# One tile's decay per mixer step, key products last on VectorE, and the retention's decay moved into the rotary tables: a hybrid retention/HGRN2 decoder layer on eight cores

## The chip, the cores and the metric

The kernel runs on the 8 cores of one Trainium2 chip. Each core does the same program on its own data: 2048 prompt tokens of one sequence and 128 sample tokens. The metric is the device time in microseconds of the slowest core.

## The reference, cut to what matters

One decoder layer: RMSNorm, a combined input projection into retention (rq, rk, rv, rg) and HGRN2 (hq, hf, hi, hg) columns, two linear recurrences in chunked form, a per-head RMSNorm and a gate behind each, an output projection, and a squared-ReLU MLP.

```python
rq = rotary(rq, pos)
rk = rotary(rk, pos) * (RET_DK ** -0.5)
log_gamma = log(1 - 2 ** (-5 - arange(4)))               # one decay per retention head
o_r, s_ret_new = chunk_gla(rq, rk, rv, log_gamma, s_ret)
o_r = head_rmsnorm(o_r, ret_norm_w) * silu(rg)           # x * rsqrt(mean(x*x) + 1e-6) * w

f = lb_h + (1 - lb_h) * sigmoid(hf)
o_h, s_hg_new = chunk_gla(silu(hq) * HG_DK ** -0.5, 1 - f, hi, log(f), s_hg)
o_h = head_rmsnorm(o_h, hgrn_norm_w) * silu(hg)
x = x + concat(o_r, o_h) @ w_out
x = x + square(relu(rmsnorm(x) @ w_up)) @ w_down
```

## The kernel before, in words

A core's 2176 tokens are 17 tiles of 128: tiles 0 to 15 are the prompt, tile 16 the samples. The program has two stages. The mixer projects each tile and runs both recurrences; it is written as steps s = 2 to 16, and step s projects tile s while it runs the recurrences of tile j = s - 2. The feed-forward stage then takes the tiles in blocks of three, with the recurrences of the samples woven in. The order on each engine is written out by hand, with one semaphore for each kind of result; there is no scheduler.

In the mixer, TensorE's order of a step is a list of eight projection units with the small products of tile j between them: transposes of the rotated q and k (`qk_transposes`, L776 and L778), of the decayed HGRN2 key (`kt_transposes`, L786), the score products (`scores_ret` L794, `scores_hg` L802), state updates, outputs, and products of a tile of ones with the squares of the outputs, which sum them over the head dimension (`sums_ret` L851 and L852, `sums_hg` L858). The gate and forget columns are projected for two tiles at once, the forget ones in even steps. For the retention the decay of a query row is left out of the scores and of the output; so the epsilon of its norm is not one number but differs by row and head, and L852 adds it as a second product, of ones with the small table `epsr`.

ScalarE loads its function tables twice in every step, once for the gates and once for logarithms and exponentials. For the HGRN2 decay it takes the logarithm of f (`log_f`, into B2), VectorE sums it along time (`scan`, L1272, into B3), ScalarE takes the exponentials of the sum and of its negative (`exp_f`), and VectorE multiplies: `kt_qt` writes the decayed key (L1281) and query (L1286) to pair buffers ktP and qtP. A forget or query column unit holds two heads of two tiles, so both halves of a pair are needed before either tile's scores. ScalarE also squares x for the RMSNorm of tile s + 3 (`square_x`, L1540, then two tiny instructions), after which VectorE writes the normed row (`normed`, hbf, L1167), casts states, copies transposes (`copy_hT`), and makes the reciprocal roots of the head norms (`rstd_ret`, `rstd_hg`).

VectorE's `rotary(i, 0)` and `rotary(i, 1)` multiply the projected q and k by cosine and sine into rt (L1252, L1253); GpSimd combines them (L620, L621) into qrot and ktm. GpSimd also decays the states (Sr L637, Sh L642), multiplies outputs by their norms (`normed_ret` L648, `normed_hg` L654), and issues, in steps up to 10, two transfers each that stage weights. `copy_qkT` (L1183) brings the transposed q and k from PSUM to SBUF, where L794 reads them.

Of the kernel before, what the change touches and what calls it, by code (L numbers as in the profile page):

```python
# [15 lines left out]
NT = 17  # L16
# [55 lines left out]
def build_nc():  # L72
# [22 lines left out]
    epsr_d = din("epsr", [2, 2, 512], BF16)  # L95
# [3 lines left out]
    gtab_d = din("gtab", [128, 2, 2, 4])  # L99
# [13 lines left out]
    with ExitStack() as ctx:  # L113
# [6 lines left out]
        gtab = A("gtab", [2, 2, 4], F32)  # L120
        masks = A("masks", [4, 128], BF16)
        nwT = A("nwT", [2], F32)
        epsr = A("epsr", [2, 512], BF16)
# [145 lines left out]
        d_gt = sem("d_gt")  # L269

# [105 lines left out]
        NCST = 4  # L376
# [47 lines left out]
        def _(sp):  # L424
# [28 lines left out]
            load_cs(0)  # L453
            for n in range(6, 10):
                load_win(n)
            load_x_mixer(2)
            load_consts(((gtab, gtab_d),), d_gt)
# [6 lines left out]
            sp.wait_ge(g_pad, 3)  # L464
            load_consts(((nwT, nwT_d), (masks, masks_d), (epsr[0:2], epsr_d), (rowm, rowm_d)), d_cst)
# [126 lines left out]
        def _(g):  # L592
# [11 lines left out]
            for tile in (epsr, ktz[0], ktz[1]):  # L604
                g.memset(tile, 0.0).then_inc(g_pad, 1)
# [50 lines left out]

            rotated_q(0)
            rotated_q(1)
            rotated_k(0)
            rotated_k(1)  # L660
            g.wait_ge(d_gt, 16)
# [3 lines left out]
            for s in range(2, 18):  # L665
                j = s - 2
                decayed_ret(j)
                decayed_hg(j, 0)
                if s < NT:
                    rotated_q(s)  # L670
                normed_ret(j)
                if s < NT:
                    rotated_k(s)
                decayed_hg(j, 1)
                normed_hg(j)
                stage(2 * j)
                stage(2 * j + 1)
# [49 lines left out]
        def _(pe):  # L727
# [69 lines left out]
            def scores_hg(j):  # L797
                pe.wait_ge(v_qtT, j + 1)
                pe.wait_ge(v_ktT, j + 1)
# [189 lines left out]
            def sample_sums(s):  # L989

                pe.wait_ge(v_us, 8 * s + 8)
                pe.wait_ge(a_sqs, s + 1)
                sq = (sqr if s < 2 else sqh)[:, 0:256]
                mm = pe.matmul(ps[7][:, 0:256], lhsT=ones, rhs=sq, start=True, stop=s >= 2)
                if s < 2:
                    mm = pe.matmul(ps[7][:, 0:256], lhsT=ones, rhs=epsr[:, 1, 256 * s:256 * s + 256], start=False, stop=True)
                mm.then_inc(p_sss, 1)
# [156 lines left out]
        def _(v):  # L1154
# [172 lines left out]
            v.wait_ge(g_pad, 3)  # L1327
            for s in range(2, 17):
# [195 lines left out]
        def _(a):  # L1524
# [94 lines left out]
            def rstd_ret(j):  # L1619
# [4 lines left out]
                a.activation(out=rsr, in_=ps[T1 if j < 16 else 7], func=AF.Ln, scale=1.0 / 128).then_inc(a_lr, 1)  # L1624
# [61 lines left out]
            for s in range(2, 17):  # L1686
# [40 lines left out]
                if s % 2 == 0 and s < 16:  # L1727
                    exp_f(s + 1)
# [20 lines left out]
            def rstd_sample(s):  # L1749

                a.wait_ge(p_sss, s + 1)
                if s < 2:
                    a.activation(out=rsr[:, 0:256], in_=ps[7][:, 0:256], func=AF.Ln, scale=1.0 / 128.0).then_inc(a_ls, 1)
                else:
                    a.activation(out=rsr[:, 0:256], in_=ps[7][:, 0:256], func=AF.Ln, scale=1.0 / 128.0, bias=epst).then_inc(a_ls, 1)
# [50 lines left out]
            rstd_ret(15)  # L1806
# [57 lines left out]
def _consts():  # L1864
# [30 lines left out]
    for j in range(16):  # L1895
# [7 lines left out]
        "epsr": epsr,  # L1903
# [52 lines left out]
```

## Time and profile before

| | before |
|---|---|
| device time, median of 3 runs | 919.07 us (918.7 to 921.28) |
| the profiled execution's own time | 919.04 us |
| span of the profiled execution, slowest core | 917.2 us (the cores: 914.3 to 917.2) |
| TensorE busy | 863.2 us, 94% |
| VectorE, ScalarE, GpSimd busy | 434.3, 444.4, 296.9 us |
| chain that ended last, TensorE's share | 82% |

The span runs from the first to the last instruction of the slowest core; the device time holds a little more around it. Of the span, the mixer's steps 2 to 16 take from about 73 to 352 us. In the rows below, times are microseconds from the span's start.

### The profile page before, as it was taken

Reading aid. Unit: us, or ns where it says so; the run is one execution under the profiler, and the core shown is the slowest. Engines: PE = TensorE matmul, PEld = TensorE weight load, DVE = VectorE, ACT = ScalarE, POOL = GpSimd, SP = SyncE. Lnnn points to the kernel's source line nnn. Section 1 sums busy time; section 2 is a strip of 40 time slices with the busy share of each in tenths; the row PEclk is TensorE's granted clock in tenths of the full one; section 3 lists DMA queues with packets and bytes.
Section 4 is the critical chain, followed back from the end, with each engine's and each line's share of the span. In section 5 each row is a group of like instructions: output and inputs, shape, how many; then the busy total and the mean of one; then the engine's idle time right before and its main releaser. Section 6 shows DMA issues by size and latency. Waiting matters only on the chain.

```text
span 917.2 us, 18221 instructions; the slowest of 8 cores (914.3 to 917.2 us)
## 1 busy us (share of the span) xinstructions
PE 863.2 (94%) x5986; PEld 520.3 (57%) x5986; DVE 434.3 (47%) x657; ACT 444.4 (48%) x818; POOL 296.9 (32%) x313
## 2 busy tenths in 40 slices
PE   2669999999999999899999999999999999999997
PEld 2336777667666774664456545654465445644763
DVE  3654776776767768421245132532266116721512
ACT  4655887887788765431236222631254114511421
POOL 2201655566546544331025200540055103610220
PEclk9979999999999999999999999999999999999999
DMA  8990699999995029575657975698459955885793
GB/s 262 331 303 24 88 130 138 133 131 128 130 144 79 1 81 320 199 243 194 229 192 256 314 249 189 228 326 304 152 200 302 312 193 183 284 289 180 220 319 132
DMA packets 36990, 186.04 MB, mean 203 GB/s; under 512 B 4514, under 2 KB 6818, under 8 KB 22436
## 3 DMA queue, kind: packets, MB, share of 16 engines
q1 hardware_dynamic: 32020, 166.01, 54.7%
q0 software_dynamic: 4880, 18.88, 17.3%
q8 instruction: 51, 0.84, 0.4%
q14 instruction: 39, 0.32, 0.1%
HBM read 185.92 MB, written 36.70 MB: 243 GB/s over the span
## 4 chain that ended last, share of the span: by engine, by line
PE 82%; ACT 6%; issue 4%; DMA 4%; DVE 2%; POOL 1%; SPq 0%; DVEq 0%; ACTq 0%; POOLq 0%
PE ps L1046 25%; PE ps L1094 23%; PE ps L747 11%; PE ps L757 7%; PE ps L942 5%; DMA wf<-w_in 3%; PE ps L1068 2%; DMA xt<-x 1%; PE ps L961 1%; POOL Sr L637 1%; ACT win L1553 1%; PE ps L917 1%; PE ps L986 1%; PE ps L1013 1%; PE ps L753 1%
## 5 line engine op out<-in xcount | busy, mean ns | idle before, releaser
L1046 PE MATMUL ps<-h2T,wring 128*128 128x384 bf16 (+1 forms) x1488 | 233.7, 317 | 0.0
L1094 PE MATMUL ps<-wring,aT 128*128 128x512 bf16 x960 | 212.3, 379 | 0.0
L718 POOL TENSOR_TENSOR aT<-rl 128x384 bf16<-128x384 f32 (+1 forms) x96 | 83.2, 867 | 363.6 <-ACT rl L1789 363.1
L1046 PEld LDWEIGHTS ps<-h2T,wring 128*128 128x128 bf16 x1488 | 144.3, 98 | 81.5
L1789 ACT ACTIVATE rl<-ps 128x384 f32<-128x384 f32 (+1 forms) x192 | 89.6, 473 | 143.1 <-PE ps L1046 138.4
L1094 PEld LDWEIGHTS ps<-wring,aT 128*128 128x128 bf16 x960 | 93.6, 98 | 110.2
L757 PE MATMUL ps<-win,ogT 128*128 128x512 bf16 x544 | 131.9, 389 | 13.0 <-ACT win L1553 13.0
L747 PE MATMUL ps<-ogT,win 128*128 128x256 bf16 x1024 | 124.8, 277 | 6.4 <-ACT win L1553 2.9
L1421 DVE TENSOR_TENSOR aT<-rl 128x384 bf16<-128x384 f32 (+1 forms) x96 | 61.4, 642 | 111.8 <-ACT rl L1789 111.0
L747 PEld LDWEIGHTS ps<-ogT,win 128*128 128x128 bf16 x1024 | 99.2, 99 | 24.4 <-issue 10.3
L757 PEld LDWEIGHTS ps<-win,ogT 128*128 128x128 bf16 x544 | 52.1, 100 | 70.1 <-issue 21.0
L1398 DVE TENSOR_TENSOR Xb<-Xb,ps 128x512 f32<-128x512 f32 x34 | 21.8, 683 | 104.5 <-PE ps L942 104.5
L1771 ACT ACTIVATE h<-Xb 128x1024 bf16<-128x1024 f32 x17 | 17.9, 1056 | 98.9 <-DVE Xb L1398 98.9
L1430 DVE TENSOR_TENSOR Xb<-Xb,ps 128x512 f32<-128x512 f32 x32 | 20.6, 684 | 92.8 <-PE ps L1094 70.5
L1780 ACT ACTIVATE h2T<-ps 128x1024 bf16<-128x1024 bf16 x17 | 17.4, 1022 | 74.7 <-PE ps L961 74.7
L942 PE MATMUL ps<-wout,ogT 128*128 128x512 bf16 x224 | 50.6, 379 | 0.0
L620 POOL TENSOR_TENSOR qrot<-rt,rt 128x256 bf16<-128x256 f32 x17 | 14.1, 829 | 89.4 <-DVE rt L1253 89.4
L637 POOL TENSOR_TENSOR Sr<-Sr,gtab 128x512 f32<-128x512 f32 x16 | 16.6, 1039 | 80.9 <-DVE Sr L1216 80.9
L642 POOL TENSOR_TENSOR Sh<-Sh,lastP 128x512 f32<-128x512 f32 x32 | 33.5, 1046 | 18.8 <-DVE Sh L1224 18.8
L1408 DVE SCALAR_TENSOR_TENSOR h<-Xb,ss,nffn 128x1024 bf16<-128x1024 f32 x17 | 22.2, 1306 | 33.0 <-ACT ss L1532 33.0
L942 PEld LDWEIGHTS ps<-wout,ogT 128*128 128x128 bf16 x224 | 21.7, 98 | 25.3
L1224 DVE TENSOR_TENSOR Sh<-Sh,ps 128x512 f32<-128x512 f32 x32 | 21.7, 678 | 15.0 <-PE ps L833 15.0
(176 smaller groups left out, 1157.6 us busy)
## 6 DMA issues: line engine op xcount, KB each, us to landing
wring<-wu_s SPq DMA_DIRECT2D x48, 1024.0 KB, 4.9
wring<-wd_s SPq DMA_DIRECT2D x48, 1024.0 KB, 9.1
wf<-w_in SPq DMA_DIRECT2D x16, 1024.0 KB, 11.8
xt<-x SPq DMA_DIRECT2D x17, 512.0 KB, 13.9
Xb<-x SPq DMA_DIRECT2D x17, 512.0 KB, 10.2
wu_s<-w_up POOLq DMA_DIRECT2D x8, 1024.0 KB, 24.8
wd_s<-w_down POOLq DMA_DIRECT2D x8, 1024.0 KB, 47.7
y<-Xb SPq DMA_DIRECT2D x16, 512.0 KB, 9.5
```

The lines of the kernel that those rows point to most:

```text
L637: g.tensor_tensor(out=Sr, in0=Sr, in1=bc_last(gtab[:, 0, 1, :], 128), op=ALU.mult).then_inc(g_Sr, 1)
L642: g.tensor_tensor(out=Sh, in0=Sh, in1=last.broadcast_to([128, 4, 128]), op=ALU.mult).then_inc(g_Sh, 1)
L718: g.tensor_tensor(out=aT[:, f, 0:n], in0=rl[m % 4][:, 0:n], in1=rl[m % 4][:, 0:n], op=ALU.mult).then_inc(g_aT, 1)
L747: mm = pe.matmul(ps[bank][:, 256 * k:256 * k + 256].rearrange("p (i t) -> p i t", i=2), lhsT=win[n][:, kc, h * 128:(h + 1) * 128], rhs=hT[ ...
L757: mm = pe.matmul(ps[bank], lhsT=hT[:, i, kc, :], rhs=win[n][:, kc, :], start=kc == 0, stop=kc == 7)
L942: mm = pe.matmul(ps[bank], lhsT=ogT[:, i, mc, :], rhs=wout[:, mc, half * 512:(half + 1) * 512], start=mc == 0, stop=mc == 7)
L1046: mm = pe.matmul(ps[bank][:, 0:n], lhsT=wup[w % NR][:, kc, (f % 4) * 128:(f % 4 + 1) * 128], rhs=h2T[:, kc, 0:n], start=kc == 0, stop=kc == 7)
L1094: mm = pe.matmul(ps[2 * l + half], lhsT=aT[:, 4 * q + f, l * 128:(l + 1) * 128], rhs=wdn[w % NR][:, f, half * 512:(half + 1) * 512], start ...
L1398: op = v.tensor_tensor(out=xh, in0=xh, in1=ps[OP_BANKS[l][half] if b == 0 else 6 + half], op=ALU.add)
L1408: v.scalar_tensor_tensor(out=h2[t % 2], in0=Xb[b % 2][:, l, :], scalar=ss2[:, t % 2, :], in1=nffn, op0=ALU.mult, op1=ALU.mult).then_inc(v_ ...
L1421: v.tensor_tensor(out=aT[:, f, 0:n], in0=rl[m % 4][:, 0:n], in1=rl[m % 4][:, 0:n], op=ALU.mult).then_inc(v_aT, 1)
L1789: a.activation(out=rl[m % 4][:, 0:n], in_=ps[up_bank(b, f)][:, 0:n], func=AF.Relu).then_inc(a_rl, 1)
```

## The change

- ScalarE and VectorE treat one tile's logarithm, scan and exponentials in each step. Before, an even step took the logarithms and exponentials of tiles s and s + 1, and `kt_qt` of the odd tile came in the odd step.
- On ScalarE the exponentials of the decay go behind the retention's norm: `rstd_ret` is split in two, its logarithm ahead of `square_hg`, its exponential behind.
- VectorE's step has rotary q, scan, rotary k behind the retention's gate, and `kt_qt` as its last entry, behind `normed`.
- The retention's decay of the query, one factor per row and head, is multiplied into a rotary table: GpSimd writes `qtab` for tile s + 1 at the end of step s, and `rotary(i, 0)` reads it. The norm's epsilon becomes one number, given as the bias of the logarithm, and the second product L852 and its table go.
- TensorE's waits for kt and qt are for the pair's second tile. At the start, gtab is loaded earlier.

```diff
+            def decayed_cs(i):
+                if i == 0:
+                    g.wait_ge(d_gt, 16)
+                g.wait_ge(d_cs[i // 2 % 2], 16 * (i // 4 + 1))
+                if i >= 1:
+                    g.wait_ge(v_rotq, i)
+                tab = cs[i // 2 % 2][:, :, i % 2, :].unsqueeze(2).broadcast_to([128, 2, 4, 64])
+                pw = gtab[:, 0 if i < 16 else 1, 2, :].unsqueeze(1).unsqueeze(3).broadcast_to([128, 2, 4, 64])
+                g.tensor_tensor(out=qtab, in0=tab, in1=pw, op=ALU.mult).then_inc(g_qtab, 1)
...
                 decayed_hg(j, 1)
                 normed_hg(j)
+                if s + 1 < NT:
+                    decayed_cs(s + 1)
                 stage(2 * j)
                 stage(2 * j + 1)
...
+            def pair_end(j):
+                return min(j // 2 * 2 + 2, NT)
...
-                pe.wait_ge(v_ktT, j + 1)
+                pe.wait_ge(v_ktT, pair_end(j))
...
-                pe.matmul(ps[T1], lhsT=ones, rhs=sqr, start=True, stop=False)
-                pe.matmul(ps[T1], lhsT=ones, rhs=epsr[:, 0 if j < 16 else 1, :],
-                          start=False, stop=True).then_inc(p_ssr, 1)
+                pe.matmul(ps[T1], lhsT=ones, rhs=sqr, start=True, stop=True).then_inc(p_ssr, 1)
...
+                if cb == 0:
+                    v.wait_ge(g_qtab, i + 1)
+                    pv = ps[bank].rearrange("p (h two d) -> p h two d", h=4, two=2)
+                    for k in range(2):
+                        op = v.tensor_tensor(out=rt[k].rearrange("p (h two) d -> p h two d", two=2), in0=pv,
+                                             in1=qtab[:, k].unsqueeze(2).broadcast_to([128, 4, 2, 64]), op=ALU.mult)
+                    op.then_inc(v_rotq, 1)
+                    return
...
                 gated_ret(j)
-                if first_half:
-                    scan(s)
-                    rotary(s, 0)
-                    kt_qt(s)
-                    rotary(s, 1)
-                    if s < 16:
-                        scan(s + 1)
-                else:
-                    kt_qt(s)
-                    rotary(s, 0)
-                    rotary(s, 1)
+                rotary(s, 0)
+                scan(s)
+                rotary(s, 1)
                 state_hg(j, 1)
                 values_ret(s)
                 gated_hg(j)
                 if s + 3 < NT:
                     normed(s + 3)
+                kt_qt(s)
...
                 cast_ret(j)
-                if s % 2 == 0:
-                    log_f(s)
+                log_f(s)
                 cast_hg(j, 0)
-                if s % 2 == 0 and s < 16:
-                    log_f(s + 1)
                 if 2 < s < NT - 2:
                     copy_hT(s + 2)
-                if s % 2 == 0:
-                    exp_f(s)
+                log_ret(j)
                 square_hg(j)
-                rstd_ret(j)
+                root_ret(j)
+                exp_f(s)
...
                 rstd_hg(j)
-                if s % 2 == 0 and s < 16:
-                    exp_f(s + 1)
```

VectorE in an even step, from the scan to the end of the step, as it stands before (B_0 and B_1 are the buffers of the even and the odd tile, hbf the normed row):

```order
L1272 SCALAR_TENSOR_TENSOR B_0_100<-scanm,B_0_81 128x512
L1252 TENSOR_TENSOR rt_96<-ps,cs_104 128x512
L1253 TENSOR_TENSOR rt_97<-ps,cs_104 128x512
L1281 SCALAR_TENSOR_TENSOR ktP_118<-B_0_94,B_0_100 128x512
L1286 SCALAR_TENSOR_TENSOR qtP_116<-B_0_102,B_0_81 128x512
L1252 TENSOR_TENSOR rt_98<-ps,cs_104 128x512
L1253 TENSOR_TENSOR rt_99<-ps,cs_104 128x512
L1272 SCALAR_TENSOR_TENSOR B_1_101<-scanm,B_1_115 128x512
L1224 TENSOR_TENSOR Sh<-Sh,ps 128x512
L1293 TENSOR_TENSOR vp_77<-ps,gtab 128x512
L1240 SCALAR_TENSOR_TENSOR t1h<-ps,nwT,gatehP_125 128x512
L1167 TENSOR_SCALAR hbf_93<-xt_91,ss_54 128x1024
```

and the same stretch of the changed kernel, with the next step's copy_qkT as its last row:

```order
L1266 TENSOR_TENSOR rt_96<-ps,qtab 128x512
L1266 TENSOR_TENSOR rt_97<-ps,qtab 128x512
L1293 SCALAR_TENSOR_TENSOR B_0_100<-scanm,B_0_81 128x512
L1273 TENSOR_TENSOR rt_98<-ps,cs_104 128x512
L1274 TENSOR_TENSOR rt_99<-ps,cs_104 128x512
L1236 TENSOR_TENSOR Sh<-Sh,ps 128x512
L1314 TENSOR_TENSOR vp_77<-ps,gtab 128x512
L1252 SCALAR_TENSOR_TENSOR t1h<-ps,nwT,gatehP_125 128x512
L1179 TENSOR_SCALAR hbf_93<-xt_91,ss_54 128x1024
L1302 SCALAR_TENSOR_TENSOR ktP_118<-B_0_94,B_0_100 128x512
L1307 SCALAR_TENSOR_TENSOR qtP_116<-B_0_102,B_0_81 128x512
L1195 COPY qkT<-ps 128x1024
```

The two products of ktP and qtP have moved from the middle of the step to its end, behind hbf and ahead of the next step's copy of qkT; the scan of the odd tile has left the even step.

ScalarE in an even step, from the retention's square to the square of x, before:

```order
L1611 ACTIVATE sqr<-ps 128x512
L1639 ACTIVATE Sbr<-Sr 128x512
L1586 ACTIVATE B_0_81<-B_0_94 128x512
L1648 ACTIVATE Sbh_108<-Sh 128x512
L1586 ACTIVATE B_1_115<-B_1_95 128x512
L1546 ACTIVATE ogT<-ps 128x1024
L1595 ACTIVATE lastP_120<-B_0_100 128x8
L1596 ACTIVATE B_0_81<-B_0_100 128x512
L1598 ACTIVATE B_0_100<-B_0_100 128x512
L1617 ACTIVATE sqh<-ps 128x512
L1624 ACTIVATE rsr<-ps 128x512
L1626 ACTIVATE rsr<-rsr 128x512
```

and now, in every step:

```order
L1625 ACTIVATE sqr<-ps 128x512
L1655 ACTIVATE Sbr<-Sr 128x512
L1600 ACTIVATE B_0_81<-B_0_94 128x512
L1664 ACTIVATE Sbh_108<-Sh 128x512
L1560 ACTIVATE ogT<-ps 128x1024
L1638 ACTIVATE rsr<-ps,epst 128x512
L1631 ACTIVATE sqh<-ps 128x512
L1642 ACTIVATE rsr<-rsr 128x512
L1609 ACTIVATE lastP_120<-B_0_100 128x8
L1610 ACTIVATE B_0_81<-B_0_100 128x512
L1612 ACTIVATE B_0_100<-B_0_100 128x512
L1554 ACTIVATE hbf_93,ss_54<-xt_91 128x1024
```

The three exponentials of the decay stand behind the norm's two instructions and the HGRN2 square, and ahead of the square of x.

GpSimd at the end of a step, in the changed kernel, from the key's rotation on:

```order
L619 TENSOR_TENSOR ktm_112<-rt_98,rt_99 128x4x64
L620 TENSOR_TENSOR ktm_112<-rt_99,rt_98 128x4x64
L652 TENSOR_TENSOR Sh<-Sh,lastP_120 128x512
L664 TENSOR_TENSOR ogT<-t1h,rsh 128x512
L631 TENSOR_TENSOR qtab<-cs_104,gtab 128x512
L608 DMA wu_s<-w_up 256x2048 x2
```

The row of qtab is new; what stands around it is as before.

## Rows read from the trace of the kernel before

**Rows 1.** Waits of TensorE, whole span: us in total, times, longest.

```profile
PE ps L858 <- ACT rsr L1624: 5.4, 8, 0.7
PE ps L917 <- DVE rt L1253: 0.6, 1, 0.6
```

**Rows 2.** TensorE in order of time: start, us, instruction, idle before it.

```profile
98.07 0.38 PE L794 MATMUL ps<-qkT 128*128 128x128 bf16 x4 [0.16 <-issue]
...
115.74 0.39 PE L794 MATMUL ps<-qkT 128*128 128x128 bf16 x4
...
181.09 0.38 PE L852 MATMUL ps<-epsr,ones 128*128 128x512 bf16 x1
181.31 0.22 PE L841 MATMUL ps<-ATh,vph 128*128 128x128 bf16 x1
...
189.82 0.39 PE L794 MATMUL ps<-qkT 128*128 128x128 bf16 x4
...
202.25 0.38 PE L858 MATMUL ps<-sqh,ones 128*128 128x512 bf16 x1 [0.70 <-ACT rsr L1624]
...
300.65 0.39 PE L794 MATMUL ps<-qkT 128*128 128x128 bf16 x4
...
351.67 1.89 PE L917 MATMUL ps<-wout,ogT 128*128 128x512 bf16 x8 [0.57 <-DVE rt L1253]
```

**Rows 3.** ScalarE in order of time, steps 7 and 8.

```profile
183.79 1.04 ACT L1540 ACTIVATE hbf<-xt 128x1024 bf16<-128x1024 f32 x1
...
186.32 0.63 ACT L1634 ACTIVATE rsh<-rsh 128x512 f32<-128x512 f32 x1
...
194.30 0.60 ACT L1567 ACTIVATE B<-ps 128x512 f32<-128x512 f32 x1 [1.60 <-PE ps L747]
...
196.21 0.60 ACT L1611 ACTIVATE sqr<-ps 128x512 bf16<-128x512 f32 x1
...
197.22 0.62 ACT L1586 ACTIVATE B<-B 128x512 f32<-128x512 f32 x1
...
198.78 1.01 ACT L1546 ACTIVATE ogT<-ps 128x1024 bf16<-128x1024 bf16 x1
199.68 0.21 ACT L1595 ACTIVATE lastP<-B 128x8 f32<-128x8 f32 x1
...
201.04 0.58 ACT L1617 ACTIVATE sqh<-ps 128x512 bf16<-128x512 f32 x1
```

**Rows 4.** VectorE in order of time, steps 4 and 6 to 8.

```profile
127.24 0.69 DVE L1281 SCALAR_TENSOR_TENSOR ktP<-B,B 128x512 bf16<-128x512 f32 x1 [0.83 <-ACT B L1598]
127.85 1.22 DVE L1286 SCALAR_TENSOR_TENSOR qtP<-B,B 128x512 bf16<-128x512 f32 x1
...
167.13 1.21 DVE L1272 TENSOR_TENSOR_SCAN B<-scanm,B 128x512 f32<-128x512 f32 x1
...
170.10 1.01 DVE L1167 TENSOR_SCALAR hbf<-xt,ss 128x1024 bf16<-128x1024 f32 x1
171.03 0.68 DVE L1183 COPY qkT<-ps 128x1024 bf16<-128x1024 bf16 x1
...
185.78 0.75 DVE L1167 TENSOR_SCALAR hbf<-xt,ss 128x1024 bf16<-128x1024 f32 x1 [0.38 <-ACT ss L1532]
...
197.05 0.75 DVE L1232 SCALAR_TENSOR_TENSOR t1r<-ps,nwT,gateP 128x512 f32<-128x512 f32 x1 [1.31 <-ACT sqr L1611]
```

**Rows 5.** GpSimd in order of time, steps 4 and 6 to 7.

```profile
127.30 1.21 POOL L621 TENSOR_TENSOR qrot<-rt,rt 128x256 bf16<-128x256 f32 x1
...
168.83 0.72 POOL L621 TENSOR_TENSOR ktm<-rt,rt 128x256 bf16<-128x256 f32 x1
169.51 1.05 POOL L642 TENSOR_TENSOR Sh<-Sh,lastP 128x512 f32<-128x512 f32 x1
170.52 1.71 POOL L654 TENSOR_TENSOR ogT<-t1h,rsh 128x512 bf16<-128x512 f32 x1
...
184.03 1.27 POOL L648 TENSOR_TENSOR ogT<-t1r,rsr 128x512 bf16<-128x512 f32 x1
```

More of the change, by code:

```diff
@@ L98, in build_nc @@
     cs_d = din("cs", [9, 128, 2, 2, 64])
-    gtab_d = din("gtab", [128, 2, 2, 4])
+    gtab_d = din("gtab", [128, 2, 3, 4])
     masks_d = din("masks", [128, 4, 128], BF16)
@@ L119, in build_nc @@
         ident = A("ident", [128], BF16)
-        gtab = A("gtab", [2, 2, 4], F32)
+        gtab = A("gtab", [2, 3, 4], F32)
         masks = A("masks", [4, 128], BF16)
         nwT = A("nwT", [2], F32)
-        epsr = A("epsr", [2, 512], BF16)
+        qtab = A("qtab", [2, 4, 64], F32)
         ones = A("ones", [128], BF16)
@@ L269, in build_nc @@
         d_gt = sem("d_gt")
+        g_qtab = sem("g_qtab")
         a_ss1 = sem("a_ss1")
@@ L374, in build_nc @@
         v_y = sem("v_y")
-        NCST = 4
+        NCST = 3
         FREE = {5: a_tanh, 4: a_silq, 3: a_gate, 7: a_gateh, 0: v_rotq, 1: v_rotk, 2: v_vp, 6: a_vph}
@@ L453, in _ @@
             load_cs(0)
+            load_consts(((gtab, gtab_d),), d_gt)
             for n in range(6, 10):
@@ L456, in _ @@
             load_x_mixer(2)
-            load_consts(((gtab, gtab_d),), d_gt)
             for n in range(10, 13):
@@ L463, in _ @@
             load_x_mixer(4)
[L464 to L465 removed]
+            load_consts(((nwT, nwT_d), (masks, masks_d), (rowm, rowm_d)), d_cst)
             load_cs(1)
@@ L603, in _ @@
             g.memset(scanm[:, 1, :].rearrange("p (n t) -> p n t", t=8)[:, :, 0:1], 0.0).then_inc(g_scanm, 1)
-            for tile in (epsr, ktz[0], ktz[1]):
+            for tile in ktz:
                 g.memset(tile, 0.0).then_inc(g_pad, 1)
@@ L655, in normed_hg @@
                                 op=ALU.mult).then_inc(g_ogh, 1)
+            decayed_cs(0)
             rotated_q(0)
+            decayed_cs(1)
             rotated_q(1)
@@ L660, in _ @@
             rotated_k(1)
-            g.wait_ge(d_gt, 16)
+            decayed_cs(2)
             g.wait_ge(d_cst, 16 * NCST)
@@ L797, in scores_hg @@
             def scores_hg(j):
-                pe.wait_ge(v_qtT, j + 1)
-                pe.wait_ge(v_ktT, j + 1)
+                pe.wait_ge(v_qtT, pair_end(j))
+                pe.wait_ge(v_ktT, pair_end(j))
                 pe.wait_ge(v_ATm, j + 1)
@@ L993, in sample_sums @@
                 sq = (sqr if s < 2 else sqh)[:, 0:256]
[L994 to L997, printed above, removed]
+                pe.matmul(ps[7][:, 0:256], lhsT=ones, rhs=sq, start=True, stop=True).then_inc(p_sss, 1)
             def up_begin(f, c0, c1):
@@ L1253, in rotary @@
                 v.tensor_tensor(out=rt[r0 + 1], in0=pv, in1=bc_mid(tab[:, 1, i % 2, :], 8),
-                                op=ALU.mult).then_inc(v_rotq if cb == 0 else v_rotk, 1)
+                                op=ALU.mult).then_inc(v_rotk, 1)
             def decay(i):
@@ L1326, in _ @@
             v.wait_ge(d_cst, 16 * NCST)
-            v.wait_ge(g_pad, 3)
+            v.wait_ge(g_pad, 2)
             for s in range(2, 17):
@@ L1617, in square_hg, with log_ret @@
                 a.activation(out=sqh, in_=ps[RO if j < 16 else 6], func=AF.Square).then_inc(a_sqh, 1)
-            def rstd_ret(j):
+            def log_ret(j):
                 a.wait_ge(p_ssr, j + 1)
@@ L1623, in rstd_ret, with root_ret @@
                     a.wait_ge(g_ogr, j)
-                a.activation(out=rsr, in_=ps[T1 if j < 16 else 7], func=AF.Ln, scale=1.0 / 128).then_inc(a_lr, 1)
+                a.activation(out=rsr, in_=ps[T1 if j < 16 else 7], func=AF.Ln, scale=1.0 / 128, bias=epst[:, 0:1]).then_inc(a_lr, 1)
+            def root_ret(j):
                 a.wait_ge(a_lr, j + 1)
@@ L1751, in rstd_sample @@
                 a.wait_ge(p_sss, s + 1)
[L1752 to L1755, printed above, removed]
+                a.activation(out=rsr[:, 0:256], in_=ps[7][:, 0:256], func=AF.Ln, scale=1.0 / 128.0, bias=epst).then_inc(a_ls, 1)
                 a.wait_ge(a_ls, s + 1)
@@ L1805, in _ @@
             copy_h2T(0, 0)
-            rstd_ret(15)
+            log_ret(15)
+            root_ret(15)
             square_hg(15)
@@ L1875, in _consts @@
     lg = np.log(gam)
-    gtab = np.zeros((128, 2, 2, 4), dtype=f32)
-    epsr = np.zeros((2, 2, 512), dtype=ml_dtypes.bfloat16)
+    gtab = np.zeros((128, 2, 3, 4), dtype=f32)
     p = np.arange(128)
@@ L1880, in _consts @@
         gtab[:, kind, 0, :] = np.exp(-(j[:, None] + 1) * lg[None, :]) * SCALE
-        e = (128 * EPS * np.exp(-2 * (j[None, :] + 1) * lg[:, None])).reshape(512)
-        epsr[0, kind] = e.astype(ml_dtypes.bfloat16)
-        epsr[1, kind] = (e - epsr[0, kind].astype(np.float64)).astype(ml_dtypes.bfloat16)
+        gtab[:, kind, 2, :] = np.exp((j[:, None] + 1) * lg[None, :])
     gtab[:, 0, 1, :] = np.exp(128 * lg)[None, :]
```

2 lines of the change are left out of this document (removed).

## The prediction

> **What bounds the kernel now.** I first read the busy shares: TensorE is busy for nearly all of the span, and most of the chain of work that ended last is its own. So I looked for where TensorE still waits. The table of waits names one place above the others: the ones-product over the HGRN2 squares (L858) stands for ScalarE eight times, 0.7 us in each even step [rows 1]. The starts of the retention scores L794, one in each step, give the beat of the mixer: 98.07 in step 3 and 300.65 in step 14, so eleven steps of 18.42 us on the mean; step 3 to 4, where TensorE hardly waits, takes 17.67 [rows 2]. The rest of the span, the feed-forward, is not touched apart from two small matmuls. So the question is the beat of steps 3 to 13. Then I read ScalarE, VectorE and GpSimd in order of time in steps 7 and 8 [rows 3 to 5], to lay the new order out with their durations. I measure from S, the start of L794 in a step, since every queue waits for TensorE once per step shortly behind it.
>
> **What goes.** The product of ones with the epsilon rows (L852) falls away, once per step: from 181.09 to the next matmul at 181.31 is 0.22 us of TensorE [rows 2]. A beat that only TensorE sets would thus be 17.67 - 0.22 = 17.45 us. In even steps the wait at L858 goes too: both exponentials of the decay stood ahead of the squares and the norm on ScalarE (199.68 to 201.04, 1.36 us [rows 3]); now the retention's logarithm comes at once and the HGRN2 squares behind it, at S + 9.8, while L858 starts over a microsecond later. With 11 steps at 17.45 the change would give back 10.7 us there.
>
> **What it adds on ScalarE.** Every step now has one logarithm and one pair of exponentials ahead of the x-square (L1540). From S: the last gate activation starts 4.48 later (189.82 to 194.30), the retention's square 1.91 behind it, the logarithm 1.01 behind that, so S + 7.40 [rows 2, 3]. Logarithm, cast, copy of hT: 0.52 + 0.52 + 0.90 (three of the first kind take 197.22 to 198.78, the copy 198.78 to 199.68), so the norm's logarithm is at 9.35; it, the square and its exponential take half a microsecond each as the three above do, the decay's exponentials 1.36 [rows 3]. The x-square starts at S + 12.2. VectorE's normed row hbf comes 1.99 behind that (183.79 to 185.78), at S + 14.2; GpSimd's product with the HGRN2 norm, whose exponential starts 2.53 behind the x-square and takes 0.63, can start at S + 15.5 [rows 3, 4].
>
> **What it moves on VectorE.** Rotary, scan, rotary now follow the retention's gate; the scan starts 0.84 + 0.67 + 0.60 + 0.60 behind the retention's square (0.84 is 196.21 to 197.05), at S + 9.1, in good time for the exponentials [rows 3, 4]. TensorE's two small waits for the key rotary go (0.57 us once, at L917 [rows 1]). But kt and qt now stand behind hbf, and copy_qkT of the next step, which TensorE's next L794 waits for, behind them. Undisturbed, hbf takes 0.75 and kt 0.69, and the next instruction starts 0.08 before such an end (127.24 + 0.69 against 127.85) [rows 4]. With 0.67, 0.61 and 0.61 for the three, 0.68 for the copy and 0.2 until L794, the next S would come at S + 17.0: no delay, as the beat is 17.45.
>
> **Why these are not the durations.** GpSimd and VectorE hold each other up. At 127.24 kt takes 0.69; GpSimd's L621 starts at 127.30 and takes 1.21 in place of the 0.72 of an undisturbed one (168.83), and qt at 127.85, requested during that one, takes 1.22 in place of 0.69: each waits until the other has ended, and who waited longer goes first [rows 4, 5]. The same with hbf: GpSimd's L642 starts at 169.51, hbf at 170.10 takes 1.01, and VectorE's next instruction starts 1.52 behind the start of L642 [rows 4, 5]. The copy from PSUM at 171.03 keeps its 0.68 beside GpSimd's L654, so what reads PSUM I leave unheld [rows 4, 5]. The Trainium skill ("SBUF — State Buffer", "Who interferes with whom") says that GpSimd has only VectorE's second port pair and that the holder keeps it for the whole instruction; by that rule a product behind a 1.27 us GpSimd instruction loses up to that, and this trace agrees in the rows just named.
>
> **Laying both queues out.** GpSimd's first rotation is held by the scan; the second starts 1.70 behind the scan (167.13 to 168.83), at S + 10.8; then the retention's norm product (1.27, L648, with the next 0.04 before its end), two rotations of k (0.7 each) and L642 at S + 14.1 [rows 4, 5]. That is 0.1 ahead of hbf. So hbf is held and VectorE is free at 14.1 + 1.52 = 15.6. The HGRN2 norm product is ready at 15.5, again 0.1 ahead, and holds VectorE up until 16.65. kt: to 17.25. By then the new qtab product waits (no row has it; 1.04 us as the other 128x512 f32 products with a broadcast, at least 0.7 as the half-size ones and at most 1.7 as the longest shown, L654 at 170.52), and holds until 18.1. qt: to 18.7; copy_qkT to 19.4; L794 at **S + 19.55**. On ScalarE nothing else is late: tanh or gate of the next step start before that. GpSimd is free again by 19.5 with its two DMA issues and is next needed some 3 us behind the new S; the rotary finds qtab ready a whole half step early. If one in five steps falls the other way at one of the two 0.1 us races (18.8, below), the mean is 19.4.
>
> **The sum.** Steps 3 to 13: 11 x (19.4 - 18.42) = +10.8. Step 2: the same walk from its rows, where the x-square of tile 4 comes first, puts S of step 3 0.4 earlier. Steps 14 to 16 have no x-square and no hbf, so TensorE sets them: between 300.65 and 351.67 there go three matmuls (0.65), two L858 waits (0.70 each by the row at 202.25, and 0.16 each for the pipeline that drains ahead of them, as the modelled end of a matmul lies 0.16 behind the next one's start: 181.09 + 0.38 against 181.31), the same way 0.73 at L917, and half a microsecond of small waits for VectorE, -3.6 [rows 1, 2]. The matmul of tile 15 lies ahead of a wait for ScalarE and gives nothing; the two of the samples give 0.2. Loading gtab earlier, the shorter memsets and the first two qtab products lie under the weights' transfers at the start, 0. Together +10.8 - 4.2 = **+6.6**: the profiled execution, 919.04, stands at the median of 919.07, so **925.5 us**.
>
> **Rivals.** A. The races fall the other way: hbf before L642, or kt before the norm product. The same walk gives a beat of 18.75 to 18.85, 11 x 0.38 = +4.2, and the total 919: no change. For it: both margins are 0.1 us, about what the walk is exact to; against: both lean the same way. By the Trainium skill ("SBUF — State Buffer", "Who interferes with whom") the order of issue decides who blocks; the rows at 127.24 and 127.30 agree. B. On the faster side: the products meet little of GpSimd (it runs earlier than I lay out, or its products are done before hbf). It decides below a beat of 18.8. With only qt held by the norm product (0.53) the copy would end at S + 17.6 and the beat be 17.8: 11 x -0.62 - 4.2 = -11, 908 us. For it: GpSimd waits much of a step in other stretches, and the lengthening is of no cost now; against: its queue is full in just this one. C. Worse than forecast: each race lost in each step and qtab at 1.7 us in place of 1.04: beat 19.55 to 20.2, 927 to 934 us. D. The mask path: tanh, its affine step and the mask of step s+1 start from the same ScalarE queue, some 0.7 us later than now against TensorE; by itself it gives a beat of 17.7 and is hidden behind the copy; were it alone, 908.
>
> **Numbers.** Forecast with its upper tail C: 0.42 and 0.10. A: 0.25. B and D: 0.23. What a measurement of this kernel can tell from no change is 0.3%, 2.8 us. Forecast and C are slower, B faster; of A most is within 0.3%, a little on each side: faster 0.27, same 0.23, slower 0.50. The range goes from B's 908.5 to 930.5 inside C. The forecast's own range is 922 to 930.
>
> **What would show it.** Right: L858 without waits; a new wait of about 2 us for L794 in steps 4 to 14, released by VectorE's copy of qkT; kt and qt above 0.69 us on the mean, GpSimd's products lengthened; steps 14 to 16 shorter than now. Wrong: L794 on time with a beat near 17.5 to 17.8, kt and qt at 0.7, or hbf starting before the decay of Sh on GpSimd. A qtab product far from 1.04 us would shift the beat by the difference.

## The result and the profile after

The changed kernel takes 930.02 us (median of 4 runs, 926.61 to 938.26) against 919.07 us (median of three, 918.7 to 921.28) for the kernel before on the same chip: a ratio of 1.0124 [1.0085, 1.0162], so slower by 1.2%. A fourth run of the kernel before, 991.57 us, is left out, as it fell in a slower state that some executions of any kernel show, with the cores of a die at a lower granted clock. The forecast was 925.5 us, +0.7%; its range ended at 930.5.

The page of the profiled execution (its own time 929.75 us; span, busy time of each engine, the chain's shares by engine):

```profile
span 928.2 us, 18232 instructions; the slowest of 8 cores (917.0 to 928.2 us)
PE 863.1 (93%) x5968; PEld 522.4 (56%) x5968; DVE 455.3 (49%) x657; ACT 442.7 (48%) x818; POOL 319.4 (34%) x329
PE 68%; issue 10%; DVE 8%; ACT 7%; DMA 5%; POOL 1%; DVEq 1%; ACTq 0%; SPq 0%; POOLq 0%
```

TensorE's share of the chain fell from 82 to 68%, VectorE's rose from 2 to 8%, and the cores, 3 us apart before, are now 11 us apart. Waits of TensorE on core 7, the slowest (us in total, times, longest):

```profile
PE ps L811 <- DVE qkT L1195: 18.6, 12, 2.1
...
PE ps L873 <- ACT sqh L1631: 1.3, 1, 1.3
...
PE ps L803 <- DVE ktP L1302: 0.5, 2, 0.3
```

L873 is the L858 of before: its eight waits [rows 1] are gone. In their place stands one wait in each of twelve steps: the retention scores (L811, before L794) wait for VectorE's copy of qkT. TensorE's starts of the scores on core 7 in steps 5 to 8 and 14, and the first wide matmuls of the last tiles (L932, before L917):

```profile
134.19 0.48 PE L811 MATMUL ps<-qkT 128*128 128x128 bf16 x4 [2.08 <-DVE qkT L1195]
...
155.55 0.38 PE L811 MATMUL ps<-qkT 128*128 128x128 bf16 x4 [1.66 <-DVE qkT L1195]
...
175.26 0.58 PE L811 MATMUL ps<-qkT 128*128 128x128 bf16 x4 [2.09 <-DVE qkT L1195]
...
195.74 0.38 PE L811 MATMUL ps<-qkT 128*128 128x128 bf16 x4 [1.20 <-DVE qkT L1195]
...
314.57 0.38 PE L811 MATMUL ps<-qkT 128*128 128x128 bf16 x4 [1.18 <-DVE qkT L1195]
...
362.84 1.89 PE L932 MATMUL ps<-wout,ogT 128*128 128x512 bf16 x8
```

Call the time from one start of the scores to the next a beat. Core 7 has four kinds of it: 18.8, 19.7, 21.4 (134.19 to 155.55) and 20.5 us (175.26 to 195.74). Before they were 17.67 and 19.27 in turn. Step 6 on VectorE, from the scan to the copy (S = 155.55):

```profile
164.65 1.22 DVE L1293 TENSOR_TENSOR_SCAN B<-scanm,B 128x512 f32<-128x512 f32 x1
...
169.82 1.42 DVE L1179 TENSOR_SCALAR hbf<-xt,ss 128x1024 bf16<-128x1024 f32 x1 [0.93 <-ACT ss L1546]
171.16 1.80 DVE L1302 SCALAR_TENSOR_TENSOR ktP<-B,B 128x512 bf16<-128x512 f32 x1
172.88 1.52 DVE L1307 SCALAR_TENSOR_TENSOR qtP<-B,B 128x512 bf16<-128x512 f32 x1
174.33 0.68 DVE L1195 COPY qkT<-ps 128x1024 bf16<-128x1024 bf16 x1
```

and on GpSimd:

```profile
169.63 1.06 POOL L652 TENSOR_TENSOR Sh<-Sh,lastP 128x512 f32<-128x512 f32 x1
171.14 1.27 POOL L664 TENSOR_TENSOR ogT<-t1h,rsh 128x512 bf16<-128x512 f32 x1 [0.45 <-ACT rsh L1650]
172.37 1.49 POOL L631 TENSOR_TENSOR qtab<-cs,gtab 128x512 f32<-128x512 f32 x1
```

All three VectorE products are held in turn: hbf (0.75 us by itself) behind the decay of Sh, kt (0.69) behind the HGRN2 norm product, qt (0.69) behind qtab. Without a hold they would end 2.6 us earlier (0.67 + 1.11 + 0.83). Two steps of the same core show how small the difference between the kinds is. VectorE's kt in steps 3 and 4, then GpSimd's norm product:

```profile
111.28 0.68 DVE L1302 SCALAR_TENSOR_TENSOR ktP<-B,B 128x512 bf16<-128x512 f32 x1
...
130.11 1.79 DVE L1302 SCALAR_TENSOR_TENSOR ktP<-B,B 128x512 bf16<-128x512 f32 x1
```
```profile
111.27 1.82 POOL L664 TENSOR_TENSOR ogT<-t1h,rsh 128x512 bf16<-128x512 f32 x1 [0.46 <-ACT rsh L1650]
...
130.08 1.27 POOL L664 TENSOR_TENSOR ogT<-t1h,rsh 128x512 bf16<-128x512 f32 x1 [0.44 <-ACT rsh L1650]
```

In both the product's start is recorded ahead of kt's. Where it leads by 0.01 us kt still goes first and the product waits (1.82); where it leads by 0.03 us the product goes first and kt waits (1.79). The beat is 0.9 us longer in the second case. It is so on all cores: in steps 3 to 13 kt was held 23 times, with the product 0.019 to 0.029 us ahead each time; in the 65 steps in which kt went first the product was at most 0.020 us ahead. On cores 4 and 6, where kt was never held, it was at most 0.011 ahead. The Trainium skill ("SBUF — State Buffer", "Who interferes with whom") says that the order of issue decides who blocks, and for the whole instruction. These rows agree with the second: the loser's row is longer by nearly all of the other's time (1.79 for 0.68 + 1.27, 1.82 for 1.27 + 0.68). For the first they agree only with the 0.02 us in mind: by the recorded starts alone the product would have gone first in both.

The slowest beats have another cause. Windows of core 7 (length, busy time of PE, PEld, DVE, ACT and POOL with their instructions, granted clock of TensorE, DMA share, GB/s): a beat of 21.4, one of 19.7, the first 3.7 us of step 7, a beat of 18.8.

```profile
134.19:155.55 21.36, 19.45 (x158) 13.59 (x159) 14.95 (x21) 14.54 (x25) 11.63 (x12) 0.92 1.01 124
155.55:175.26 19.71, 17.62 (x158) 12.75 (x159) 15.75 (x23) 14.54 (x25) 11.71 (x12) 1.00 1.00 132
175.26:178.99 3.73, 3.73 (x22) 2.83 (x23) 1.01 (x2) 0.00 (x0) 0.00 (x0) 0.54 1.04 146
195.74:214.55 18.81, 17.62 (x158) 12.74 (x159) 14.94 (x23) 14.53 (x26) 12.27 (x14) 1.00 0.99 133
```

The same 158 matmuls take 17.62 us in two of them and 19.45 in the first, where the granted clock is 0.92. Behind the idle 2.09 us ahead of 175.26 it is 0.54, the lower level (1.2 of 2.4 GHz), for 3.7 us; the 1.2 or 1.66 us ahead of the other beats has no such stretch behind it. A beat with one is longer by 21.36 - 19.71 = 1.65 us, or 20.48 - 18.81 = 1.67. Spans and mean granted clock by core:

```profile
core 0: 928.0 us, clock 0.987
...
core 4: 917.0 us, clock 0.995
...
core 6: 917.4 us, clock 0.990
core 7: 928.2 us, clock 0.986
```

Cores 4 and 6 have only beats of 18.8. Core 0 has seven with kt held and three with the lower clock. On core 7, steps 3 to 13 hold six beats with kt held (0.89 each) and four with the lower clock (1.66 each): 11 x 18.81 + 6 x 0.89 + 4 x 1.66 = 218.9, and 95.74 to 314.57 is 218.83.

### The profile page after: what moved, and what is told of

Read it like the earlier page. It is cut to its first block, busy times and chain, and to the rows that moved or that the text cites. A ratio compares the mean times of both kernels' runs of the same rounds, so it can differ in the third digit from the quotient of the medians.

```text
span 928.2 us, 18232 instructions; the slowest of 8 cores (917.0 to 928.2 us)
## 1 busy us (share of the span) xinstructions
PE 863.1 (93%) x5968; PEld 522.4 (56%) x5968; DVE 455.3 (49%) x657; ACT 442.7 (48%) x818; POOL 319.4 (34%) x329
## 3 DMA queue, kind: packets, MB, share of 16 engines
q0 software_dynamic: 4880, 18.88, 17.7%
## 4 chain that ended last, share of the span: by engine, by line
PE 68%; issue 10%; DVE 8%; ACT 7%; DMA 5%; POOL 1%; DVEq 1%; ACTq 0%; SPq 0%; POOLq 0%
PE ps L1058 25%; PE ps L1106 22%; PE ps L761 6%; PE ps L957 5%; DMA wf<-w_in 5%; PE ps L1080 2%; DVE qtP L1307 2%; ACT hbf L1554 2%; PE ps L771 1%; DVE B L1293 1%; POOL Sr L647 1%; DVE qkT L1195 1%; DVE rt L1266 1%; ACT sqr L1625 1%; PE ps L932 1%
## 5 line engine op out<-in xcount | busy, mean ns | idle before, releaser
L761 PE MATMUL ps<-ogT,win 128*128 128x256 bf16 x1024 | 130.5, 285 | 6.2 <-ACT win L1567 3.4
L761 PEld LDWEIGHTS ps<-ogT,win 128*128 128x128 bf16 x1024 | 102.7, 102 | 24.4 <-issue 6.9
L771 PEld LDWEIGHTS ps<-win,ogT 128*128 128x128 bf16 x544 | 52.0, 99 | 68.9 <-issue 17.6
L619 POOL TENSOR_TENSOR qrot<-rt,rt 128x256 bf16<-128x256 f32 x17 | 24.9, 1467 | 44.8 <-DVE rt L1266 44.8
L631 POOL TENSOR_TENSOR qtab<-cs,gtab 128x512 f32<-128x512 f32 x17 | 23.0, 1354 | 40.4 <-DMA gtab<-gtab 24.9
```

The lines of the kernel that those rows point to most:

```text
L631: g.tensor_tensor(out=qtab, in0=tab, in1=pw, op=ALU.mult).then_inc(g_qtab, 1)
L761: mm = pe.matmul(ps[bank][:, 256 * k:256 * k + 256].rearrange("p (i t) -> p i t", i=2), lhsT=win[n][:, kc, h * 128:(h + 1) * 128], rhs=hT[ ...
L771: mm = pe.matmul(ps[bank], lhsT=hT[:, i, kc, :], rhs=win[n][:, kc, :], start=kc == 0, stop=kc == 7)
```

## The experiments

The first four ran beside 20 runs of the kernel before (918.34 us), the next three beside 16 (918.84), the last three beside 15 (917.73). Each diff is cut and is against the changed kernel. Where beats are listed they are those of steps 3 to 13.

**e1: kt and qt ahead of hbf.** One line moved in VectorE's step.

```diff
+                kt_qt(s)
                 if s + 3 < NT:
                     normed(s + 3)
-                kt_qt(s)
```

> The changed kernel with one swap on VectorE: kt and qt of a step ahead of the normed row hbf instead of behind it. Theory P (VectorE's kt, qt and hbf and GpSimd's products hold each other up at the end of a step, and TensorE's scores wait for the copy behind them): kt and qt run while hbf still waits for ScalarE, only hbf is left in front of copy_qkT, which comes some 1.5 us before TensorE needs it. The wait of L811 for copy_qkT goes, the beat is 17.5 to 17.8 us, the clock stays up, 905 to 911 us. Rival Q (ScalarE's longer chain ahead of the x-square is what is late, whatever the order behind it): the wait stays above 0.5 us and the time above 914.

905.58 us, 0.9859 [0.9842, 0.9877]; the cores 902.0 to 904.3. The beats are 17.46 and 17.97 in turn. VectorE on core 0 in step 6:

```profile
161.95 0.75 DVE L1302 SCALAR_TENSOR_TENSOR ktP<-B,B 128x512 bf16<-128x512 f32 x1
162.63 1.21 DVE L1307 SCALAR_TENSOR_TENSOR qtP<-B,B 128x512 bf16<-128x512 f32 x1
163.76 1.53 DVE L1179 TENSOR_SCALAR hbf<-xt,ss 128x1024 bf16<-128x1024 f32 x1
165.22 0.68 DVE L1195 COPY qkT<-ps 128x1024 bf16<-128x1024 bf16 x1
```

qt and hbf are still held, but kt and qt now use the time in which hbf's scale isn't there yet, and the copy is early enough: no wait for it is left. The rest of the change is worth 1.4%; the place of kt and qt cost all of that and 1.2% more. A small new wait remains in even steps, for the mask (L819, 0.4 us at most).

**e2: the wait filled.** TensorE makes the four kt transposes four times over for tiles below 14, 0.66 us more work in each step, and the same result.

```diff
-                for h in range(4):
-                    mm = pe.transpose(out=PST(T1)[:, h, :], in_=k_of(j, h), identity=ident)
+                for _ in range(4 if j < 14 else 1):
+                    for h in range(4):
+                        mm = pe.transpose(out=PST(T1)[:, h, :], in_=k_of(j, h), identity=ident)
```

> The changed kernel with the four transposes of kt done four times over (tiles 0 to 13), 0.66 us of more matmuls in each step in which TensorE waits 1.1 to 2.1 us right behind them. Theory C (an unbroken wait of 2.1 us is what makes TensorE's clock fall for the next step, 1.66 us each time): the longest wait becomes about 1.4 us, the beats stay at 18.8 and 19.7, none of 20.5 or 21.4 is left, no core is above 923, time 921 to 925. Rival (the spread between cores has another source, the added matmuls are paid): no better than 930.

924.5 us, 1.007 [1.005, 1.009], where the changed kernel had 1.0124 [1.0085, 1.0162]: it looks faster though it does more, but the two intervals still touch, and the races fell otherwise (kt was held in at most four of the eleven steps on any core, where core 0 had seven and core 7 six). What it does show is the beats: 18.8 and 19.7 on all cores, none of 20.5 or 21.4, though kt was held 19 times. Core 0, steps 3 to 13, as one window:

```profile
96.00:310.00 214.00, 205.89 (x1919) 151.22 (x1918) 165.15 (x238) 161.31 (x278) 130.09 (x127) 1.00 0.88 116
```

The granted clock is whole; in the changed kernel 95.74 to 314.57 has 0.97.

**e3: qtab made early.** GpSimd writes qtab for step s between the decays of Sr and Sh in step s, and not at the end of step s - 1.

```diff
-            decayed_cs(2)
...
                 decayed_ret(j)
+                if s < NT:
+                    decayed_cs(s)
...
-                if s + 1 < NT:
-                    decayed_cs(s + 1)
```

> The changed kernel with GpSimd's qtab product for tile s moved from the end of step s-1 to step s, between the decays of Sr and Sh. Theory P: the qtab product no longer stands between kt and qt when the norm product came first, so the lost race costs nothing more: every beat is 18.7 to 18.8, no wait above 1.3 us, no fall of the clock, all cores within a microsecond of 917, time 918 to 920. Rival Q (it is ScalarE's chain): no change, 927 to 931. The danger: the rotary of q waits for qtab, then the beat is above 19 in all steps.

918.89 us, 1.0007 [0.9996, 1.0019]: no change against before. The beats are 18.75 to 18.87 on every core, but for three of 18.96 to 19.01; the wait for the copy is 0.8 to 1.4 us. Waits for the copy on core 4, the slowest:

```profile
PE ps L810 <- DVE qkT L1194: 13.5, 12, 1.2
```

On core 4 kt still takes 0.68 us in some of these steps and 1.8 in others, and the beat is the same to 0.05 us. With qtab out of the way qt is either held behind the norm product (1.75 us in step 5) or runs at once behind the late kt (0.68 in step 6), so the 0.9 us of a lost race is qtab's in the end.

**e4: the tables alone.** The order of before on every engine, with the rotary tables, the epsilon as a bias and one matmul less per step.

```diff
-                pe.wait_ge(v_ktT, pair_end(j))
+                pe.wait_ge(v_ktT, j + 1)
...
-                rotary(s, 0)
-                scan(s)
-                rotary(s, 1)
+                if first_half:
+                    scan(s)
+                    rotary(s, 0)
+                    kt_qt(s)
+                    rotary(s, 1)
...
+                else:
+                    kt_qt(s)
+                    rotary(s, 0)
+                    rotary(s, 1)
...
-                kt_qt(s)
```

> The kernel before with only the part on the epsilon: decay of q in the rotary table, one matmul less per step, the order of all engines as before, the qtab product at the end of GpSimd's step. Theory P: TensorE keeps its waits for ScalarE in even steps, and gets the 0.22 us of the matmul back only in steps where it does not wait, or in all if ScalarE's squares move up with it: 915 to 918.5. If the qtab product collides with VectorE's work at the start of the next step: no gain or up to 1 us per pair lost, 919 to 926.

918.08 us, 0.9995 [0.9981, 1.0008]. Beats of 17.46 in odd steps, but 19.29 to 19.52 in even ones:

```profile
PE ps L870 <- ACT rsr L1642: 7.5, 8, 1.0
```

It is the wait of [rows 1], now 1.0 us where it was 0.7: in odd steps the matmul less gives its 0.2 us, in even steps it only makes TensorE wait longer for ScalarE.

**e5: the order alone.** The kernel before with the new order on ScalarE, VectorE and TensorE's waits, but without qtab: the second product, its table and the epsilon rows as before.

```diff
-            def decayed_cs(i):
...
-                if s + 1 < NT:
-                    decayed_cs(s + 1)
...
-                pe.matmul(ps[T1], lhsT=ones, rhs=sqr, start=True, stop=True).then_inc(p_ssr, 1)
+                pe.matmul(ps[T1], lhsT=ones, rhs=sqr, start=True, stop=False)
+                pe.matmul(ps[T1], lhsT=ones, rhs=epsr[:, 0 if j < 16 else 1, :],
+                          start=False, stop=True).then_inc(p_ssr, 1)
```

> The kernel before with only the new order of ScalarE, VectorE and TensorE's waits; epsilon rows and second matmul kept, no qtab. Theory P: the beat of steps 3 to 13 is set by VectorE's end of the step, not by TensorE, so the extra matmul costs nothing there; without qtab, GpSimd has one product less to put between kt and qt, so each beat is 18.7 to 18.8 and no wait is longer than 1.3 us; from steps 14 to 16 some 0.6 us less is gained than in the changed kernel. 918 to 921 us. Rival: the loss needs the qtab product and tables, then the order alone is faster than before, 908 to 914.

920.1 us, 1.0014 [1.0, 1.0028]; every beat 18.75 to 18.83, with the wait for the copy in each:

```profile
PE ps L797 <- DVE qkT L1186: 11.8, 12, 1.1
```

Neither half of the change moves the time by itself; together they cost 1.2%. The beat of 18.8 is set by VectorE's end of step, with TensorE's extra 0.2 us inside the wait.

**e6: GpSimd waits for qt.** The changed kernel; GpSimd starts the decay of Sh, the norm product and qtab only when VectorE has written qt of this step.

```diff
                     rotated_k(s)
+                    g.wait_ge(v_qtT, s + 1)
                 decayed_hg(j, 1)
```

> The changed kernel, VectorE's order untouched (hbf, kt, qt, copy_qkT), but GpSimd waits at the end of each step until qt is written before it decays Sh, multiplies by the HGRN2 norm and makes qtab. It takes the collision away and keeps the order. Theory P: hbf 0.75 us, kt and qt 0.69 us each, the copy ends before TensorE asks for it, beat 17.5 to 18.0 us, 905 to 910 us. Rival R (kt and qt are too late behind ScalarE's x-square whatever GpSimd does): a beat of 18 or more and 912 or above. The danger: GpSimd's products come too late for ScalarE's cast of Sh or for the state decay of the next step.

911.44 us, 0.9927 [0.9908, 0.9946], slightly above what I expected. VectorE's end of step on core 0:

```profile
163.59 0.75 DVE L1180 TENSOR_SCALAR hbf<-xt,ss 128x1024 bf16<-128x1024 f32 x1 [0.93 <-ACT ss L1547]
164.25 0.68 DVE L1303 SCALAR_TENSOR_TENSOR ktP<-B,B 128x512 bf16<-128x512 f32 x1
164.86 0.69 DVE L1308 SCALAR_TENSOR_TENSOR qtP<-B,B 128x512 bf16<-128x512 f32 x1
165.46 0.68 DVE L1196 COPY qkT<-ps 128x1024 bf16<-128x1024 bf16 x1
```

In the same order as in the changed kernel each product takes its own 0.7 us, hbf to the end of the copy 2.6 us where step 6 above takes 5.2, and TensorE no longer waits for the copy. So the order on VectorE isn't too long by itself; GpSimd's products make it so. What was left out of my expectation is the mask of the next step, which waits up to 1.1 us in even steps (beats 17.46 and 18.69):

```profile
PE ps L820 <- DVE ATm L1214: 6.9, 7, 1.1
```

**e7: kt, qt and the mask first.** e1, and in even steps the mask of the scores ahead of VectorE's affine step of the decay (on ScalarE's tanh).

```diff
+                mask_ret(j)
...
-                mask_ret(j)
...
+                kt_qt(s)
                 if s + 3 < NT:
                     normed(s + 3)
-                kt_qt(s)
```

> The first experiment (kt and qt ahead of hbf) with one more swap on VectorE: the retention's mask ahead of the affine step of the forget gate in even steps. There the 0.4 us wait of L819 for the mask goes, even beats fall from 17.97 to 17.46 us, six or seven of them: 901.5 to 903.5 us. Rival: the logarithm of f on ScalarE or the second affine step becomes late, no gain over 905.6.

902.7 us, 0.983 [0.9815, 0.9846], the fastest of all; cores 898.6 to 900.8, beats 17.46 nearly throughout (one of 17.6 on each core, and one of 18.4 on the slowest). That is the 17.45 us which the prediction worked out for a step that only TensorE sets.

**e8: the race won.** GpSimd's norm product waits for hbf, so kt stands ahead of it in every step.

```diff
                 decayed_hg(j, 1)
+                if s + 3 < NT:
+                    g.wait_ge(v_h, s + 4)
                 normed_hg(j)
```

> The changed kernel with one wait more on GpSimd: the HGRN2 norm product (L664) waits for hbf of tile s + 3, so kt always stands ahead of it. Theory P (whether the norm product or kt starts first is decided by about 0.02 us; each lost race is worth 0.9 us, and the clock comes on top): every beat 18.8 on every core, the wait for copy_qkT 1.1 to 1.2, no beat of 20.5 or 21.4, cores within 3 us of each other, 917 to 920 us. Rival (the cores differ for another reason, such as DMA or the clock itself): the cores stay 10 us apart and the slowest is at 926 to 930.

918.66 us, 1.001 [1.0, 1.0019]; the cores lie within 3 us (914.8 to 917.8), every beat of steps 3 to 13 is 18.75 to 18.83 (on three cores one of 18.97). So one wait that changes who goes first takes the changed kernel from 930 to 919 and makes its cores alike.

**e9: the race lost.** kt waits for the same exponential as the norm product.

```diff
                 if s + 3 < NT:
                     normed(s + 3)
+                if s + 3 < NT:
+                    v.wait_ge(a_rh, j + 1)
                 kt_qt(s)
```

> The changed kernel with one wait more on VectorE: kt waits for the HGRN2 norm's exponential, for which the norm product on GpSimd waits as well. Theory P: if the norm product gets the port first in every step, every wait is 2.1 us and beats alternate between 19.7 and 21.4 (the clock falls behind each whole wait, and the slow beat's wait is 1.7 with no fall behind it): mean 20.5, 11 x (20.5 - 18.42) - 4 = +19, 934 to 939 us, all cores alike. If VectorE hears of the exponential first, kt goes first, still some 0.1 later than now, and the kernel is at 918 to 922. Either way all cores are alike. Rival: the cores still differ by 10 us.

940.29 us (938.08 to 941.56), 1.0243 [1.0226, 1.026]; cores 931.0 to 936.5. kt is held in every step but one (step 7, on all cores; the wait behind it is 1.29). The waits of core 5:

```profile
177.34 0.38 PE L811 MATMUL ps<-qkT 128*128 128x128 bf16 x4 [2.09 <-DVE qkT L1195]
...
197.91 0.38 PE L811 MATMUL ps<-qkT 128*128 128x128 bf16 x4 [1.29 <-DVE qkT L1195]
...
217.62 0.38 PE L811 MATMUL ps<-qkT 128*128 128x128 bf16 x4 [2.09 <-DVE qkT L1195]
...
238.99 0.41 PE L811 MATMUL ps<-qkT 128*128 128x128 bf16 x4 [1.66 <-DVE qkT L1195]
```

The time is a little above what I expected: step 2 is longer by 1.2 us too (21.87), and the lower clock doesn't keep to my rule. Over the eight cores it followed 21 of 40 waits of 2.1 us, 3 of 8 of 2.35, and 15 of 40 of 1.6 to 1.7 us, of which my theory said none. In the changed kernel it was 9 of 11 of 2.1 us and 1 of 12 of 1.66 (on core 1, behind 307.84, which makes that beat 19.12 in place of 17.46).

**e10: the race lost, the wait filled.** e9 with the transposes of e2; the edit is the two diffs together.

> As the run before, and TensorE makes the four kt transposes four times over for tiles below 14 (0.66 us of work in the wait; the output is the same). Theory P (the beats of 21.4 are the granted clock after a whole idle stretch of 2.1 us, not a longer walk): all beats 19.7, no granted clock below full in steps 3 to 13, 925 to 929 us if the race is lost in every step, so 9 us faster than the run before though it has more work; if the race is won in every step, both are at 918 to 922. Rival (the 21.4 is the walk itself): no gain over the run before.

932.13 us (929.26 to 933.24), 1.0151 [1.0129, 1.0173], 8 us faster than e9 with 0.66 us more work in each step. All beats of steps 3 to 13 but that of step 7 (18.9) are 19.64 to 19.84. The same stretch as in e9, core 4, the first 3.8 us of step 9 and the whole beat:

```profile
215.74:219.50 3.76, 3.76 (x41) 3.45 (x42) 2.24 (x4) 0.60 (x1) 0.00 (x0) 1.00 0.93 125
215.74:235.45 19.71, 18.35 (x168) 13.35 (x171) 14.96 (x21) 14.54 (x25) 11.65 (x12) 1.00 1.00 129
```

In e9 the first stretch (217.62 to 221.40 on core 5) has a granted clock of 0.65 and the beat takes 21.37 us. The waits for the copy in e10 were 0.6 to 1.4 us, and one of 1.7 on each core, and none had the lower clock behind it. So the lost races without the clock make 932.1 - 918.7 = 13.5 us in all. Of it 1.2 is in step 2, and 0.7 is the repeated transposes where no wait takes them in (step 14 to 15 is 18.13, in e8 17.46). The clock costs 8.2 us on top. The time of 932.13 is 3 us over the upper end of what I had expected; these two are 1.9 of it, the rest stays open.

## Why the prediction was wrong in its size

The direction was right, and so was the mechanism as far as it went; the loss was mis-sized, +6.6 us where +10.7 was measured between the two profiled executions. The step that failed is the price of TensorE's new wait: it had no term for the clock behind it. By its steps:

- **The beat that only TensorE sets, 17.45 us:** right. e1 and e7 show 17.46. The gain that the prediction put at 10.7 us for the eleven steps is there as soon as nothing else is late.
- **ScalarE's and VectorE's times from S:** right within 0.1 us. In step 6 the scan is at S + 9.1 (9.1), the x-square at 12.3 (12.2), hbf at 14.3 (14.2), the norm product at 15.6 (15.5).
- **Who holds whom:** right, by e6 and e3. The decay of Sh was 0.2 us ahead of hbf in step 6 and held it; kt behind the norm product came out at 1.80, qt behind qtab at 1.52.
- **qtab at 1.04 us:** right. In e1, where nothing holds it, core 0's row at 166.38 has 1.04.
- **The beat with kt held, 19.55 us:** 19.70. With kt first, rival A's 18.75 to 18.85: 18.81.
- **The share of races, one in five the other way:** mis-sized, and the smaller error. Core 7 lost six of eleven: without the clock its beats would have a mean of (218.83 - 6.6) / 11 = 19.29 us, not 19.4, 1.2 us less over the stretch. Core 0 lost seven, cores 4 and 6 none. I gave both margins as 0.1 us and let four steps in five lose; the margin that matters is 0.01 to 0.03 us, and which way it falls differs from step to step and core to core (23 of 88 lost in all).
- **The missing term: the clock.** The sum priced a wait as the time TensorE stands still. Here 2.1 us of standing still was followed by 3.7 us at the lower level, in four beats of core 7, 4 x 1.66 = 6.6 us. This is the step that failed. e10 shows it beside e9: the same order and the same lost races, with the wait shortened by work, and the clock's part gone, 8.2 us. In e2 it is gone too, but of the 5.5 us between the changed kernel and e2 a part is that fewer races were lost.
- **Step 2, -0.4:** 20.64 against 20.95, -0.3. **Steps 14 to 16, -3.6:** 314.57 to 362.84 is 48.27 against 51.02 [rows 2], -2.75. Step 15 gave back only 0.04 (17.31 to 17.27) of the 0.22 us of its matmul; the rest of the difference isn't traced.
- **The slowest core.** Not in the prediction at all: the time is that of the core on which lost races and the lower clock add up to most, 928.2, while cores 4 and 6 end at 917.0 and 917.4. And the slowest core of before began its step 2 late, at 77.12 (its other cores 74.1 to 76.0), core 7 of after at 75.10: -2.0 for no reason of the change.

Together: -2.0 - 0.3 + 16.25 (218.83 against 202.58) - 2.75 - 0.2 = +11.0, the difference of the spans. Of the rivals, A is what cores 4 and 6 do, and the whole kernel in e3 and e8. B's walk wasn't seen in the changed kernel. C gave the right time (927 to 934) for a wrong reason, more lost races and a longer qtab. D, hidden here, came out as the next wait in e1 and e6 (even beats of 17.97 and 18.69, where it said 17.7). Of the chances, 0.42 and 0.10 for the forecast and C add up to 0.52, more than the 0.50 given for slower.

What stays open: what moves the two starts by hundredths of a microsecond from step to step and core to core, and which waits the lower clock follows. It followed 15 of 40 waits of 1.6 to 1.7 us in e9 and 1 of 12 in the changed kernel, and missed 2 of 11 of 2.1 us there.

## What to carry to other kernels

When a walk through two queues finds the decisive starts closer than its own exactness, treat the order as undecided on each core, price both sides, and take the worst core, not the mean. Better, take the race out: here one line moved (kt and qt into the time in which VectorE waited for hbf's scale anyway) turned 1.2% lost into 1.4% gained, and with the mask 1.7%. And for a new wait of TensorE as long as these, 1.7 to 2.1 us, price the case with the lower clock behind it too, not only its own length.

## What the runs showed of the hardware

- An idle stretch of 2.1 us between stretches in which TensorE is busy throughout was followed by the lower clock in 9 of 11 cases in the changed kernel and 21 of 40 in e9 (granted 0.54 over 3.7 us in the case shown); one of 1.6 to 1.7 us in 1 of 12 and 15 of 40; one of 1.0 to 1.4 us in none of 73 in the changed kernel (steps 3 to 14, all cores). The price was about 1.66 us each time. The Trainium skill ("TensorE: Matmul & The Clock Gate", Part 1) ties the granted clock to how busy TensorE has been of late; the traces agree in so far as every fall in these steps came at one of these waits, and that filling the wait took them away.
- Work put into the wait that changes nothing in the result paid for itself: 16 small matmuls in place of 4 made e10 8 us faster than e9.
- Who goes first between VectorE and GpSimd turned on hundredths of a microsecond in the recorded starts: kt went first where the product led by up to 0.020 us, and was held where it led by 0.019 or more. An instruction that lost took its own time and nearly the whole of the other's: 0.68 and 1.79 us for kt, 1.27 and 1.82 for the norm product.
